# Prompt attention on one core: the triangle sums read the f32 softplus in one four-pass product

**Profile.** The page is one execution under the profiler, slowest core; times in us unless marked ns, Lnnn a source line. Parts: engine busy times, 40 slices in busy tenths (PEclk is TensorE's granted clock), DMA queues, the critical chain, the costliest instruction groups (busy, mean ns, idle before and its releaser), DMA issues. The chain is left out here.

```text
span 3110.1 us, 46098 instructions
## 1 busy us (share of the span) xinstructions
PE 2768.4 (89%) x17223; PEld 2427.4 (78%) x17223; DVE 1510.1 (49%) x2284; ACT 920.2 (30%) x1619; POOL 700.6 (23%) x640
## 2 busy tenths in 40 slices
PE   7999999777876888889888999999979998999888
PEld 7998888543433787789857999999966778999668
DVE  5366777687455676344143512111117874250533
ACT  5311111465765101133133310001114443231331
POOL 0001222275560222122002213000006632220020
PEclk9999999898987899889999999999989998999999
DMA  7477999766432410241463122222238883313551
GB/s 266 140 251 280 346 330 335 233 198 202 131 105 101 132 41 19 89 129 66 153 230 123 62 96 106 95 84 102 88 119 263 269 275 131 100 53 125 204 169 62
DMA packets 277470, 489.89 MB, mean 158 GB/s; under 512 B 42425, under 2 KB 147514, under 8 KB 276930
## 3 DMA queue, kind: packets, MB, share of 16 engines
q1 hardware_dynamic: 257986, 420.66, 40.5%
q0 software_dynamic: 15120, 51.46, 4.8%
q10 hardware_dynamic: 4176, 15.32, 1.2%
HBM read 378.83 MB, written 112.78 MB: 158 GB/s over the span
## 5 line engine op out<-in xcount | busy, mean ns | idle before, releaser
L604 PE MATMUL ps<-in_hi,w_halves 128*128 128x344 f32 x1536 | 499.1, 325 | 42.1 <-DVE in_lo L543 35.3
L606 PE MATMUL ps<-in_hi,w_halves 128*128 128x344 f32 x1536 | 494.3, 322 | 0.0
L605 PE MATMUL ps<-in_lo,w_halves 128*128 128x344 f32 x1536 | 493.8, 321 | 0.0
L604 PEld LDWEIGHTS ps<-in_hi,w_halves 128*128 128x128 f32 x1536 | 292.5, 190 | 45.6 <-DVE in_lo L543 36.0
L411 POOL TENSOR_TENSOR w_halves<-w_raw,w_halves 128x1024 fp32r<-128x1024 f32 x60 | 147.2, 2455 | 738.1 <-ACT w_halves L473 738.1
L307 PE MATMUL ps<-in_hi,w_halves 128*128 128x344 f32 x960 | 307.8, 321 | 4.9 <-DVE w_halves L272 4.9
L308 PE MATMUL ps<-in_lo,w_halves 128*128 128x344 f32 x960 | 307.2, 320 | 0.0
L309 PE MATMUL ps<-in_hi,w_halves 128*128 128x344 f32 x960 | 307.1, 320 | 0.0
L605 PEld LDWEIGHTS ps<-in_lo,w_halves 128*128 128x128 f32 x1536 | 291.9, 190 | 1.1
L606 PEld LDWEIGHTS ps<-in_hi,w_halves 128*128 128x128 f32 x1536 | 292.0, 190 | 0.0
L1664 PE MATMUL ps<-in_hi,wv_hi 128*128 128x344 f32 x696 | 228.6, 328 | 2.0 <-DVE wv_lo L1512 2.0
(11 more groups left out here) (379 smaller groups left out, 5721.7 us busy)
## 6 DMA issues: line engine op xcount, KB each, us to landing
k_pages<-in_cache_k SPq DMA_DIRECT2D x256, 256.0 KB, 4.5
v_pages<-in_cache_v POOLq DMA_DIRECT2D x160, 256.0 KB, 5.2
v_pages<-in_cache_v SPq DMA_DIRECT2D x96, 256.0 KB, 3.0
w_raw<-in_w_c SPq DMA_DIRECT2D x48, 512.0 KB, 4.3
in_raw<-og SPq DMA_DIRECT2D x120, 172.0 KB, 3.5
cc<-stage SPq DMA_DIRECT2D x40, 516.0 KB, 2.7
kq_raw<-in_w_mem SPq DMA_DIRECT2D x32, 512.0 KB, 3.9
w_words<-in_mem_k SPq DMA_DIRECT2D x16, 1024.0 KB, 6.0
```

Source lines behind the costliest of these rows:

```text
L604: pe.matmul(acc(n), w_hi[:, t, a:b], h, start=(kt == 0), stop=False)
L605: pe.matmul(acc(n), w_hi[:, t, a:b], l, start=False, stop=False)
L606: last = pe.matmul(acc(n), w_lo[:, t, a:b], h, start=False, stop=(kt == KT - 1))
```

**Timings so far.**

| measured | us |
|---|---|
| median of 3 runs | 3111.43 (3108.52 to 3114.39) |
| the profiled execution's own time | 3111.76 |
| its span | 3110.1 |
| the 96 softplus instructions on VectorE start | 586.3 to 896.2 |
| GpSimd, remainder (L1125), 96 instructions, busy over the whole span | 111.7 |
| ScalarE, rounded part of 512 columns (L1048), 48 instructions | 29.3 |
| VectorE idle before the page product (L937), for the pages' DMA | 20.1 |

**Computes.**

```python
def stick_breaking_block(q, k, v, bias, q_pos, k_pos):
    z = einsum('bqhd,bkhd->bhqk', q, k) * (SB_HEAD_DIM ** -0.5) + bias
    mask = k_pos[None, :] < q_pos[:, None]
    log_keep = jnp.where(mask, jax.nn.log_sigmoid(-z), 0.0)          # minus the softplus of z
    between = lax.cumsum(log_keep, axis=3, reverse=True) - log_keep   # sums over later keys
    a = jnp.where(mask, jnp.exp(jax.nn.log_sigmoid(z) + between), 0.0)
    return einsum('bhqk,bkhd->bqhd', a, v)
```

**Patch.** The rounded part, the remainder, their buffers, their semaphores and the rounded triangle are gone. The triangle sums are one product of the f32 triangle with the f32 softplus, in which TensorE makes four passes, and they wait for the softplus itself. The softplus buffer is taken again once the sums of three steps before are done.

```diff
             def sums(t):
                 n0 = n0_of(t)
                 o = ps[:, ZB + t % NZ, n0:512]
-                pe.wait_ge(lo_done, t + 1)
-                pe.matmul(o, tri_r[:, :], sp_hi[:, t % 3, n0:512], start=False, stop=False, skip_group_check=True)
-                last = pe.matmul(o, tri_r[:, :], sp_lo[:, t % 3, n0:512], start=False, stop=top(t), skip_group_check=True)
+                pe.wait_ge(sp_done, t + 1)
+                last = pe.matmul(o, k.c("neg_tri"), sp_[:, t % 3, n0:512], start=False, stop=top(t), skip_group_check=True)
...
                 if t >= 3:
                     dve.wait_ge(acc_done, accs(t - 2))
-                    dve.wait_ge(lo_done, t - 2)
+                    dve.wait_ge(sum_done, t - 2)
...
-            def high(t):
-                n0 = n0_of(t)
-                act.wait_ge(sp_done, t + 1)
-                if t >= 3:
-                    act.wait_ge(sum_done, t - 2)
-                act.copy(sp_hi[:, t % 3, n0:512], sp_[:, t % 3, n0:512]).then_inc(hi_done, 1)
...
                     if t >= 1:
                         weight(t - 1)
-                    if t + 1 < NT_:
-                        high(t + 1)
                     if t + 3 < NT_:
                         logarithm(t + 3)
...
-            def low(t):
-                n0 = n0_of(t)
-                pool.wait_ge(hi_done, t + 1)
-                pool.tensor_tensor(sp_lo[:, t % 3, n0:512], sp_[:, t % 3, n0:512], sp_hi[:, t % 3, n0:512].bitcast(f32),
-                                   ALU.subtract).then_inc(lo_done, 1)
...
                 if not last_block(t):
                     later(t)
-                if t + 1 < NT_:
-                    low(t + 1)
```

More of the change, by code:

```diff
@@ L713, in sb_prompt @@
         vtok = sb("vtok", [128, 2, T // 128, 128])
-        ident_r, mask_r, tri_r = (sb(n, [128, 128], f32r) for n in ("ident_r", "mask_r", "neg_tri_r"))
+        ident_r, mask_r = (sb(n, [128, 128], f32r) for n in ("ident_r", "mask_r"))
         zc = sb("zc", [128, 3, 512])
         sp_ = sb("softplus", [128, 3, 512])
-        sp_hi = sb("softplus_hi", [128, 3, 512], f32r)
-        sp_lo = sb("softplus_lo", [128, 3, 512], f32r)
         acc = sb("later_blocks", [128, 4, 512])
@@ L723, in sb_prompt @@
         v_in, gate_in, tables_done, vt_done, vtok_done = (sem(x) for x in ("v_in", "gate_in", "tables", "vt_done", "vtok"))
-        z_done, zc_done, e_done, l_done, sp_done, hi_done, lo_done = (
-            sem(x) for x in ("z", "zc", "e", "l", "sp", "sp_hi", "sp_lo"))
+        z_done, zc_done, e_done, l_done, sp_done = (sem(x) for x in ("z", "zc", "e", "l", "sp"))
         acc_done, sum_done, a_done, av_done, og_done, stored, zeroed = (
@@ L862, in _ @@
                 transpose_values(0, half, OB + 1 - half)
-            pe.wait_ge(tables_done, 3)
+            pe.wait_ge(tables_done, 2)
             for t in range(3):
@@ L1072, in _ @@
             prepare(0, 0)
-            for dst, src in ((ident_r, k.c("ident")), (mask_r, k.sb_mask[:, :]), (tri_r, k.c("neg_tri"))):
+            for dst, src in ((ident_r, k.c("ident")), (mask_r, k.sb_mask[:, :])):
                 act.copy(dst[:, :], src).then_inc(tables_done, 1)
@@ L1079, in _ @@
                 logarithm(t)
-            high(0)
             for p in range(PAIRS):
@@ L1120, in later @@
                 last_op.then_inc(acc_done, 1)
-            def low(t):
-                n0 = n0_of(t)
-                pool.wait_ge(hi_done, t + 1)
-                pool.tensor_tensor(sp_lo[:, t % 3, n0:512], sp_[:, t % 3, n0:512], sp_hi[:, t % 3, n0:512].bitcast(f32),
-                                   ALU.subtract).then_inc(lo_done, 1)
-            low(0)
             for t in range(NT_):
```

**Effect.** The kernel needs nearly the same time, 0.38% less.

The changed kernel takes 3101.52 us (median of 7, 3095.32 to 3104.05) against 3112.07 us beside it (median of 7, 3108.52 to 3115.07): ratio 0.9962, 95% interval 0.9949 to 0.9974, or some 11.8 us less by the ratio (10.6 us by the medians). The forecast was 3084 us, in a range of 3064 to 3106: the sign held, the size was less than half. The profiled execution after takes 3101.52 us, with a span of 3099.8 us. The softplus is at L913 now, the triangle product at L812 and the block product at L816.

What follows compares the result with a forecast made beforehand. Bound: a ring of waiting steps, its longest link GpSimd's remainder, and near the end almost TensorE itself. Gains of 2 x 11 us (first two pairs) and 6 us (last two) made 28 us: 3084 us, between 3064 and 3106.

Steps and rivals of the forecast that it cites:

- The added TensorE work: Triangle sums: the four-pass product adds 0.39 us per wide step (512 columns), about 0.29 us per mean step, 28 us over 96.
- The 52.4 us: From 600 to 740 us: TensorE's total idle time for GpSimd's remainder, most of which can go.
- The first two pairs: Head pairs one and two: VectorE and TensorE share the bound, about 93 us each falls to 82, a gain of 11 each.
- some waits for pages: First two pairs: page waits left over, allowed for in the 82 us beside 73 us of VectorE and 71 of TensorE.
- The last two pairs: Third and fourth pair: TensorE's idle time pays for its added work; a gain of 6 us together, for waits in the third.
- The way to a slower kernel: Pages' DMA holds the first two pairs, the last stretch keeps 9.5 us idle plus 9.3 us work: about 3121 us; chance 0.08.

**Why the prediction was wrong.**

The kernel became faster, as forecast, by 11.8 us and not by 28. Main cause of the gain: the rounded copy and the remainder no longer stand between the softplus and its sums. With the four-pass product put in alone, and copy and remainder still made and waited for, the kernel was 4.7 us slower than before; the full change is 0.53% or 16.5 us faster than that. Main cause of the missing 16 us: the first two of the four head pairs were put at 82 us each and took 102.2 and 87.5 us. Each starts with a wait of VectorE for the samples' pages (12.9 and 10.8 us), which the change did not shorten (10.0 and 10.1 us before), and VectorE is nearly full for the rest of the time in which pages are at work (busy 41.51 of 44 us and 46.04 of 47 us). Loading one page in four took 17 us off the changed kernel, cutting VectorE's page product and reduction to a quarter took 5 us (not clear of the intervals), and both together 44 us, with the two pairs at 72.7 and 73.7 us.

- The added TensorE work, estimated at 0.39 us for a wide step and 28 us in all: the step was right (0.40 us between starts). That this cost would be hidden in part was right too: alone it showed as 4.7 us. A one-pass product in its place, which leaves the remainder out, was 18.7 us faster than the changed kernel.
- The 52.4 us for which TensorE waited for the remainder, said to go mostly: wrong by half. Two of these waits, 10.5 and 10.7 us, were VectorE's waits for pages (10.0 and 10.1 us), and the remainder was only the last hand that passed them on. The wait for the softplus that came in its place is 25.9 us, and 24.1 us of it are the same two waits, now 13.1 and 11.0 us. Over the four pairs TensorE's idle time fell by 22.5 us and its busy time rose by 13.5 us.
- The first two pairs, put at 82 us each for a gain of 11 each: this is the step that failed. They went from 105.1 and 90.9 us (the prediction took about 93 us for each) to 102.2 and 87.5 us, 6.3 us together in place of 22. The 82 us were 73 us of VectorE's work, scaled from a stretch in the middle, and 9 us for "some waits for pages". VectorE's work came to 81 and 70 us, 151 us in place of 146; its idle time was the term that was mis-sized, 18.7 us in pair 1 and 18.2 us in pair 2, with 12.9 and 10.8 us of that in the one wait for pages. Nor was VectorE's work the only limit: with its page work at a quarter the two pairs stayed at 101.0 and 88.0 us, as the pages come no sooner. The sync engine's queue, which issues the loads, takes 4.41 us for four pages and starts the bulk of a pair's loads behind a store that waits for the pair before.
- The last two pairs, given 6 us: 1.1 and 1.7 us in the profile. TensorE was busy 59.16 of 60 us from 820 to 880 us, so its added work took back nearly all that the shorter way from softplus to sums gave, which the forecast had reckoned for this stretch; no row stood behind the 6 us. With the one-pass product these two pairs were 13.6 us shorter than in the changed kernel.
- The way to a slower kernel (pages hold the first pairs, TensorE's work adds at the end) named the right limit for the first pairs, and gave it too little weight for the size of the gain.

That the pages alone hid the rest of the forecast gain is not shown. With one page in four loaded, in both kernels, the change gained some 16 us (8 to 23); with VectorE's page work cut as well it gained only 0.27% (some 8.5 us, interval from nothing to 18 us): TensorE, with the four-pass product, is then nearly full (70.8 of 73 us in the first pair) and keeps the rest. In no pair of kernels here did the change gain 28 us. The wait at the start of the second pair was still 8.3 us with one page in four loaded, so it does not come mainly from their number. What stands ahead of them in the queue is the likely cause (the store that waits, and the loads for the next heads, behind which the DMA engines are full), but this is not shown, as issuing the pages ahead of these was not tried.

Behind the two waits the queue's pace is more likely that of issuing than of the transfers: the DMA engines are 0.77 and 0.80 busy there, moving 236 and 247 GB/s, against 297 and 304 GB/s in the waits, and single pages start 1.1 us apart even where the engines are 0.23 busy. The Trainium skill, "DMA: Bandwidth & Descriptors", section "Issuing engines are not separate DMA queues", says that starting transfers from several engines saves only the sequencer's time for issuing, usually small beside the transfer. Here that time isn't small: the 64 pages of a pair take 71 us at 4.41 us for four, in a pair of 88 us. Splitting the issues over two engines was not tried.

**What to carry to other kernels.**

A wait at the end of a chain names its last member, not its cause: look for another engine's wait of the same length further up before a change to that member is credited with all of it. Before a stage is said to be bound by its busiest engine, look at the queue that issues its loads and at what stands ahead of them in it, since it can be a limit, though it has no busy time in the profile. Where two limits lie over each other, taking either away shows little (5 and 17 us here) and both together much (44 us).

**What was not expected of the hardware.**

- Issuing four pages of 256 KB takes the sync engine's queue 4.41 us, 1.1 us a page, with the DMA engines 0.77 and 0.80 busy. With one page in four loaded and VectorE's page work cut, single pages that follow one another still start 1.1 us apart, both where the engines are 0.23 busy (607 to 626 us, the first two rows) and where they are full (661 to 665 us, the other two):

```profile
624.94 0.34 SPq L749 DMA_DIRECT2D k_pages<-in_cache_k  x1
626.05 0.34 SPq L749 DMA_DIRECT2D v_pages<-in_cache_v  x1
...
661.91 0.35 SPq L749 DMA_DIRECT2D k_pages<-in_cache_k  x1
663.03 0.35 SPq L749 DMA_DIRECT2D v_pages<-in_cache_v  x1
```

Eight loads of the same 256 KB for the heads are issued in 5.28 us, 0.7 us apart. Before each page the kernel reads the page's number into a register, before these it doesn't; that this makes the difference was not tested.

- GpSimd's additions stretch beside VectorE's long instructions. In the kernel before, a remainder of 512 columns that started while VectorE's page product ran (752.31 us, 2.28 us long) lasted 3.26 us, to 1.14 us behind the product's end, and others beside it 1.27 us. With the page product at a quarter of its columns the longest addition of two sums of blocks on GpSimd is 1.287 us; in the changed kernel it is 2.546 us. The Trainium skill, "SBUF — State Buffer", section "SBUF: two separate sides", describes one port pair that VectorE, with two inputs in SBUF, and GpSimd, reading SBUF, lock for a whole instruction, the other being held off; these rows agree.

- TensorE's granted clock fell in the waits for pages, and its work behind them cost double for a while. In the changed kernel the clock was 1.00 (2.4 GHz) from 604 to 607 us; TensorE then stood idle for 13.09 us, and from 612 to 622 us the clock was 0.50 (1.2 GHz). A four-pass product of 512 columns that started at 619.67 us lasted 2.07 us, against 1.02 us at 880.64 us with a clock of 1.00.
